# Norm means accumulated by TensorE, selections spread under attention, and reordered transfers in a two-layer inference step

### Which function is being tuned?

```python
h = rms_norm(x, g_mix[layer]) * (1 + sc1) + sh1        # shift, scale, gate = silu(c) @ w_ada + b_ada
y = ab_mixer(h) if layer % 2 == 0 else pool_mixer(h)
x = x + g1 * y
h = rms_norm(x, g_ffn[layer]) * (1 + sc2) + sh2
x = x + g2 * hier_moe(h)
```

### What does the change do?

**Norms.** PE multiplies each square block by the matrix of 1/1024 and adds up in PSUM, so the mean appears on all partitions; ACT takes the root from PSUM into `rstd`, its table loaded ahead by a tiny operation; DVE inverts 128x512 and 128x544 of it in place. Adds, row sums, diagonals, and the broadcast go away. In norms 0 and 2 ACT makes five of the squares and DVE three, and DVE adds three pairs, so PE takes five blocks. In norm 1 DVE keeps the running sum up to block 5 and PE takes the sum, block 6 and block 7. In norm 3 PE takes all eight, two after each of two pooling products, four after the sample products.

**Search.** The loop is written out; the bits are constants. An operation `ahead`, issued beside the counts, replaces the mask and the separate taking of the bit.

**Selections.** Only tiles 2 and 3 are done before attention; the others and the samples are done in four parts each (`select_mask`, with the operations of L1501 to L1512 split over `part`), one in each pair 8 to 27, and PE waits for the samples' mask ahead of sample attention.

**Transfers.** Segment 1 of the cache is gathered after the fifth tile of prompt attention, into a place of its own, and the loads of `w_out` wait for other counts. POOL issues the first gate and up loads when `dve_meta` is there, ahead of the token list. Ten of 18 row turns stand ahead of the rank products, five row copies ahead of the second Exp. Each token tile has its own place for the combining gathers, with five semaphores. SP loads `w_pool` and `state_pool` when the last expert product is issued, to places that the combine doesn't use.

The diff, cut:

```diff
+NORM_BANKS = ((0, 1, 2), (4, 5, 6), (0, 1, 2), (4, 5, 7))
+ACT_SQUARES = ((0, 2, 4, 6, 7), tuple(range(DT)), (0, 2, 4, 6, 7), tuple(range(DT)))
+SQ_ACT, SQ_DVE = (0, 5, 13, 18), (0, 4, 9, 13)
...
+def norm_chunks(n, samples=True):
+    a, b, c = NORM_BANKS[n]
+    return ((a, 0, 512), (b, 512, 1024)) + (((c, SEQ, TOK),) if samples else ())
+def pe_mean(pe, m, n, d, first=False, last=False, samples=True):
+    src = square_at(m, n, d)
+    for bank, at, end in norm_chunks(n, samples):
+        ins = pe.matmul(m.ps[:, bank, 0:end - at], m.ones, src[:, at:end], start=first, stop=last)
+    return ins
 def pe_norm(pe, m, s, n):
-    acc = square_at(m, n, 0)
-    pe.wait_ge(s["dve_sq"], SUMS[n])
-    for t in range(TT):
-        rows = tile_rows(t)
-        last = pe.matmul(m.ps[0:rows, 3, t:t + 1], acc[:, t * P:t * P + rows], m.ones[:, 0:1], start=True, stop=True)
+    pe.wait_ge(s["sq_ready"], SQ_ACT[n] + 1)
+    pe_mean(pe, m, n, 0, first=True)
+    for k, d in enumerate((1, 2, 4, 6)):
+        pe.wait_ge(s["dve_sq"], SQ_DVE[n] + k + 1)
+        last = pe_mean(pe, m, n, d, last=(d == 6))
     last.then_inc(s["pe_norm"], 1)
...
+def pe_norm_out(pe, m, s):
+    pe.wait_ge(s["dve_sq"], SQ_DVE[1] + 5)
+    pe_mean(pe, m, 1, 0, first=True)
+    for d in (6, 7):
+        pe.wait_ge(s["sq_ready"], SQ_ACT[1] + d + 1)
+        last = pe_mean(pe, m, 1, d, last=(d == 7))
+    last.then_inc(s["pe_norm"], 1)
+def pe_norm_block(pe, m, s, d):
+    pe.wait_ge(s["sq_ready"], SQ_ACT[3] + d + 1)
+    return pe_mean(pe, m, 3, d, first=(d == 0), last=(d == DT - 1), samples=False)
+def pe_norm_samples(pe, m, s):
+    pe.wait_ge(s["sq_ready"], SQ_ACT[3] + DT + 1)
+    for d in range(DT):
+        last = pe.matmul(m.ps[:, NORM_BANKS[3][2], 0:NS], m.ones, m.hT[:, d, SEQ:TOK], start=(d == 0), stop=(d == DT - 1))
...
-    act.wait_ge(s["pe_norm"], 2 * n + 1)
-    if n:
-        act.wait_ge(s["dve_diag"], n)
-    ch.go(act.activation(m.root[:, 0:TT - 1], m.ps[:, 3, 0:TT - 1], ACT.Sqrt, bias=m.eps))
-    ch.mark(act.activation(m.root[0:NS, TT - 1:TT], m.ps[0:NS, 3, TT - 1:TT], ACT.Sqrt, bias=m.eps[0:NS]), s["act_norm"], 2 * n + 1)
-    ch.join()
-    act.wait_ge(s["pe_norm"], 2 * n + 2)
-    ch.go(act.activation(m.rstd[:, 0:SEQ], m.ps[:, 0:2, :].rearrange("p b e -> p (b e)"), ACT.Copy))
-    ch.mark(act.activation(m.rstd[:, SEQ:TOK], m.ps[:, 2, 0:NS], ACT.Copy), s["act_norm"], 2 * n + 2)
+        ch.mark(act.activation(m.hT[:, :, SEQ:TOK], m.xT[:, :, SEQ:TOK], ACT.Square), s["sq_ready"], SQ_ACT[3] + DT + 1)
+    ch(act.activation(m.root[:, 0:1], m.eps, ACT.Sqrt))
+    act.wait_ge(s["pe_norm"], n + 1)
+    a, b, c = NORM_BANKS[n]
+    ch.mark(act.activation(m.rstd[:, 0:512], m.ps[:, a, :], ACT.Sqrt, bias=m.eps), s["act_norm"], 2 * n + 1)
+    ch.go(act.activation(m.rstd[:, 512:SEQ], m.ps[:, b, :], ACT.Sqrt, bias=m.eps))
+    ch.mark(act.activation(m.rstd[:, SEQ:TOK], m.ps[:, c, 0:NS], ACT.Sqrt, bias=m.eps), s["act_norm"], 2 * n + 2)
...
+    def square(d):
+        return dve.tensor_tensor(m.hT[:, d], m.xT[:, d], m.xT[:, d], ALU.mult)
+    def pair(d, squared, count):
+        dve.wait_ge(s["sq_ready"], SQ_ACT[n] + squared)
+        ch.mark(dve.tensor_tensor(m.hT[:, d], m.hT[:, d], m.hT[:, d + 1], ALU.add), s["dve_sq"], SQ_DVE[n] + count)
+    ch.mark(square(1), s["dve_sq"], SQ_DVE[n] + 1)
+    ch(square(3))
+    pair(2, 2, 2)
+    ch(square(5))
+    pair(4, 3, 3)
+    pair(6, 5, 4)
+def dve_norm(dve, ch, m, s, n, shift, gain):
+    for k, cols in ((1, slice(0, 512)), (2, slice(512, TOK))):
+        dve.wait_ge(s["act_norm"], 2 * n + k)
+        ins = dve.reciprocal(m.rstd[:, cols], m.rstd[:, cols])
...
-    ch.join()
+    if n:
+        following = 1 << (30 - n) if n < 31 else 0
+        ch.go(dve.tensor_scalar(v.ahead, v.cand[:, 0:7], (1 << (31 - n)) | following, None, ALU.bitwise_xor))
     dve.wait_ge(s["pe_cnt"], n + 1)
     ch.go(dve.tensor_scalar(v.sel[:, 6:7], m.ps[:, 0, 0:1], float(KEEP), None, ALU.is_ge))
+    ch.join()
     dve.wait_ge(s["act_cnt"], n + 1)
     ch(dve.tensor_tensor(v.sel[:, 0:6], v.cnt[:, 0:6], v.bound, ALU.is_le))
-    ch(dve.tensor_scalar(v.sel[:, 0:7], v.sel[:, 0:7], 31, 31, ALU.logical_shift_left, ALU.arith_shift_right))
...
-def decide_bit(dve, ch, m, s, v, n, bit, following):
-    ch.mark(dve.scalar_tensor_tensor(v.cand[:, 0:7], v.cur[:, 0:7], bit, v.flip[:, 0:7], ALU.bitwise_or, ALU.bitwise_xor), s["dve_cand"], n + 1)
-    ch.go(dve.tensor_scalar(following, bit, 1, None, ALU.logical_shift_right))
-    count_all(dve, ch, m, s, v, n)
-    ch(dve.scalar_tensor_tensor(v.cur[:, 0:7], v.sel[:, 0:7], bit, v.cur[:, 0:7], ALU.bitwise_and, ALU.bitwise_or))
...
-    with dve.Fori(0, 15) as i:
-        start = ch.enter(i, 16)
-        for k in range(2):
-            decide_bit(dve, ch, m, s, v, i * 2 + (k + 1), bits[k], bits[1 - k])
-        ch.leave(start, 16, 15)
-    decide_bit(dve, ch, m, s, v, 31, bits[0], bits[1])
-    ch(dve.tensor_tensor(v.cand[:, 0:7], v.cur[:, 0:7], v.flip[:, 0:7], ALU.bitwise_xor))
+    ch(dve.tensor_scalar(v.ahead, v.sel[:, 0:7], -1.0, None, ALU.add))
+    ch.mark(dve.tensor_scalar(v.cand[:, 0:7], v.ahead, 1 << 30, None, ALU.bitwise_xor), s["dve_cand"], 2)
+    for n in range(1, ROUNDS):
+        count_all(dve, ch, m, s, v, n)
+        ins = dve.scalar_tensor_tensor(v.cand[:, 0:7], v.sel[:, 0:7], 31 - n, v.ahead, ALU.logical_shift_left, ALU.bitwise_xor)
+        if n < ROUNDS - 1:
+            ch.mark(ins, s["dve_cand"], n + 2)
...
+    for i in (2, 3):
+        for part in range(4):
+            select_mask(dve, ch, m, s, i, part)
+def select_mask(dve, ch, m, s, i, part):
...
+        sp.wait_ge(s["pe_kv"], 4 if half else 4 * NCH - 4)
...
+            pool.wait_ge(s["dve_o"], 5)
+        if n == 2:
...
-    pe.wait_ge(s["dve_mask"], 7)
+    pe.wait_ge(s["dve_mask"], 1)
...
         turn_keys(half, 0)
+        pe.wait_ge(s["dve_mask"], 7)
...
+        if 4 * 2 <= n < 4 * 7:
+            select_mask(dve, ch, m, s, n // 4 + 2, n % 4)
...
+    turn_rows(0, HR_FIRST)
     pe.wait_ge(s["dve_steps"], step("dve_any", l))
...
+    turn_rows(HR_FIRST, 2 * TT)
...
+    copy_rows(0, HR_EXP)
     act.wait_ge(s["dve_steps"], step("dve_r_fine", l))
     ch.mark(act.activation(v.w1[2], v.w1[2], ACT.Exp), s["act_steps"], step("act_r_fine", l))
...
+    copy_rows(HR_EXP, 2 * TT)
...
-        act.wait_ge(s[f"g_in{t % 3}"], 32 * (3 * l + t // 3 + 1))
+        act.wait_ge(s[f"g_in{(t + 1) // 2}"], (64 if t else 32) * (l + 1))
...
-        sp.wait_ge(s["dve_steps"], step("dve_x", 0))
+        sp.wait_ge(s["pe_dn"], NTILE)
...
-    pool.wait_ge(s["dve_steps"], step("dve_tok", l))
-    pool.wait_ge(s["hr_out"], 16 * TT * (l + 1))
+    pool.wait_ge(s["dve_steps"], step("dve_meta", l))
...
+    at = entry(0)
+    pool.wait_ge(s["hr_out"], 16 * TT * (l + 1))
+    load_gate_up(pool, a, l, v.wb, *at, s["gb_in0"])
+    pool.wait_ge(s["dve_steps"], step("dve_tok", l))
...
-        if t >= 3:
-            pool.wait_ge(s["dve_yt"], TT * l + t - 2)
...
+    pe.wait_ge(s["dve_steps"], step("dve_x", 0))
     pe.wait_ge(s["pool_in"], 32)
...
+        if n in (7, 11):
+            for k in (n // 2 - 3, n // 2 - 2):
+                pe_norm_block(pe, m, s, k)
...
-    pe_norm(pe, m, s, 3)
+    for d in range(2 * (DT // 2 - 2), DT):
+        pe_norm_block(pe, m, s, d)
+    pe_norm_samples(pe, m, s)
...
-    for d in range(1, DT - 1):
-        add_square(dve, ch, m, s, 3, d)
```

146 lines of the change are left out of this document (66 added, 80 removed).

### What did one profiled run look like?

How to read it: one execution, slowest core, us unless ns; L and a number is a source line. 1 busy time by engine, 2 the same in 40 slices (tenths; PEclk the granted TensorE clock), 3 DMA queues, 4 the chain that set the end, 5 groups by cost and what they waited for, 6 DMA issues and landing times.

```text
span 2302.4 us, 28445 instructions
## 1 busy us (share of the span) xinstructions
PE 1723.1 (75%) x9013; PEld 894.2 (39%) x9014; DVE 1071.1 (47%) x2310; ACT 629.3 (27%) x976; POOL 233.8 (10%) x365
## 2 busy tenths in 40 slices
PE   2499997456875550997879967999963556999984
PEld 2264553344331110565546533333323223333324
DVE  2501224893637898773211262333325954333325
ACT  1301121002535660662220141212112322211212
POOL 0000000000130000002420002110011002111003
PEclk9699998667996565998789977999975767999995
DMA  5400001001136760005750027976642008887536
GB/s 209 163 0 2 4 6 30 9 8 27 37 110 251 269 220 27 1 2 184 256 188 0 2 87 272 306 252 219 200 159 73 4 2 289 305 288 253 183 126 226
DMA packets 128452, 302.29 MB, mean 131 GB/s; under 512 B 29245, under 2 KB 71737, under 8 KB 122185
## 3 DMA queue, kind: packets, MB, share of 16 engines
q1 hardware_dynamic: 86033, 148.29, 19.5%
q0 software_dynamic: 35392, 127.38, 16.1%
q10 hardware_dynamic: 6912, 25.17, 2.7%
HBM read 457.97 MB, written 40.20 MB: 216 GB/s over the span
## 4 chain that ended last, share of the span: by engine, by line
PE 42%; DVE 12%; DMA 5%; issue 3%; ACT 2%; POOL 1%; DVEq 0%; POOLq 0%; SPq 0%; ACTq 0%
PE ps L2047 14%; PE ps L2061 7%; PE ps L1759 5%; PE ps L2032 2%; DMA arena<-y_rows,slots 2%; DMA arena<-in_w_up_dram 1%; PE ps L1640 1%; PE ps L1989 1%; PE ps L1698 1%; PE ps L1650 1%; PE ps L1672 1%; DVE arena L2572 1%; DVE arena L1420 1%; DVE hT L564 1%; PE ps L2038 1%
## 5 line engine op out<-in xcount | busy, mean ns | idle before, releaser
L2047 PE MATMUL ps<-arena,hT 128*64 x768 | 345.4, 603 | 22.3 <-DVE arena L2287 16.8
L2048 PE MATMUL ps<-arena,hT 128*64 128x512 f32 x768 | 345.5, 603 | 0.0
L2287 DVE COPY arena<-arena 128x4096 f32 x48 | 110.1, 2294 | 249.9 <-PE ps L2048 224.4
L2047 PEld LDWEIGHTS ps<-arena,hT 128*64 128x64 f32 x768 | 102.5, 138 | 226.4 <-issue 226.4
L2061 PE MATMUL ps<-arena,hT 128*64 x384 | 179.7, 612 | 5.9 <-DVE arena L2295 5.9
L2062 PE MATMUL ps<-arena,hT 128*64 128x512 f32 x384 | 179.7, 612 | 0.0
L437 PE MATMUL ps<-arena,hT 128*128 128x512 f32 (+5 forms) x576 | 172.9, 462 | 1.2 <-ACT arena L522 1.2
L437 PEld LDWEIGHTS ps<-arena,hT 128*128 128x128 f32 (+1 forms) x576 | 93.6, 183 | 75.4 <-issue 70.4
L1759 PE MATMUL ps<-hT,arena 128*128 128x352 f32 x384 | 116.9, 468 | 2.6 <-DMA arena<-in_w_out_dram 2.6
L1403 ACT ACTIVATE arena<-arena,ints 128x768 f32<-128x768 f32 (+2 forms) x96 | 99.1, 1033 | 59.0 <-DVE ints L1450 46.8
L2048 PEld LDWEIGHTS ps<-arena,hT 128*64 128x64 f32 x768 | 102.6, 139 | 0.0
(11 more groups left out here) (473 smaller groups left out, 2924.4 us busy)
## 6 DMA issues: line engine op xcount, KB each, us to landing
arena<-in_w_gate_dram SPq DMA_DIRECT2D x48, 1024.0 KB
arena<-in_w_up_dram SPq DMA_DIRECT2D x48, 1024.0 KB
arena<-in_w_down_dram SPq DMA_DIRECT2D x48, 1024.0 KB
arena<-in_w_gate_dram POOLq DMA_DIRECT2D x48, 1024.0 KB
arena<-in_w_up_dram POOLq DMA_DIRECT2D x48, 1024.0 KB
arena<-in_w_down_dram POOLq DMA_DIRECT2D x48, 1024.0 KB
arena<-in_w_ada_dram SPq DMA_DIRECT2D x40, 1024.0 KB, 5.0
y_rows<-hT ACTq DMA_DIRECT2D x48, 512.0 KB, 6.1
```

Source lines behind the costliest of these rows:

```text
L2047: pe.matmul(ps[0:HP, 2 + k % 2, :], v.xt[:, k % 2, d, 0:HP], v.wa[:, bass.ds(slot + d * 512, 512)], start=(d == 0), stop=(d == DT - 1))
L2048: last = pe.matmul(ps[HP:P, 2 + k % 2, :], v.xt[:, k % 2, d, HP:P], v.wf[:, d * 512:d * 512 + 512], start=(d == 0), stop=(d == DT - 1))
L2287: mark(dve.tensor_copy(v.wf[:, 0:4096], v.wb[:, bass.ds(slot, 4096)]), s["dve_cg"], nth(i, k, 1) + base)
```

### How fast was the old version?

| | |
|---|---|
| median of 3 runs | 2301.22 us (2296.34 to 2301.26) |
| the profiled execution: its own time | 2304.09 us |
| its span, first to last instruction | 2302.4 us, 1.69 us around it |
| busy: PE, DVE, ACT, POOL | 1723.1, 1071.1, 629.3, 233.8 us |
| mean granted clock of PE | 0.837 of 2.4 GHz |
| HBM read and written | 457.97 and 40.20 MB |

### What did the forecast say?

PE's expert loops were taken as the bound, with gains between the large stages. Terms 23 + 17.5 + 13 + 7 + 1.5 + 9 + 8 = 79 us took the profiled 2304.1 to 2225, median 2222, range 2200 to 2250.

### Faster or slower?

The kernel now needs 3.0% less time.

The changed kernel takes 2230.41 us (median of 3 runs, 2225.61 to 2232.51), 0.9695 of the time before [0.9664, 0.9726]. The forecast was 2222 with a range from 2200 to 2250. The profiled execution took 2230.41 us, 73.7 less than the one before; 79 were forecast.

The account below looks back on a forecast made before the run.

Parts of the forecast that it names:

- Bound: Layer 0's expert loop: PE busy 280.7 of 289 us, left alone by the change; gains lie between the large stages.
- Norms: Four norms: multiplies start earlier by 4.5, 2.4, 12 (with the pool state) and 4 us, together 23.
- rival (a): Norms: wide reciprocals cost eight plain operations per column, 9.4 us per norm, 2.5 more four times: 2232; chance 0.10.
- Search: Threshold search, 31 rounds: 0.57 us less per round, taken as 17.5 us (12 to 22).
- rival (c): Search gets no shorter, since w_ada's loads and their products on PE set its pace: 2239.5; chance 0.10.
- Selections: Five selections, 34.5 us, move under attention into DVE's 18.5 us of slack: gain 13 us (0 to 18).
- Rival (b): Attention: DVE's slack comes in pieces and can't be used, so moving the selections wins nothing: 2235; chance 0.10.
- Cache gathers and `w_out`: Second segment's keys no longer 8.07 us late, gain 7 (2 to 8); out-projection's starting wait shrinks by 1.5 (0 to 2.6).
- Expert entry: Both expert entries: weights issued ahead of the row gather, rows 3 us later; gain 4.5 each, 9 us (4 to 14).
- Combining gathers: Both layers: gathers at 309 GB/s throughout, tail after the last gather unchanged; 4 us each, 8 (2 to 13).
- Rival (d): Attention: PE waits and the granted clock falls to 1.2 GHz, +97 us, 2319; decides from +79 on; chance 0.05.

Follow-up runs that it names:

- the kernel's second profile: The changed kernel run again with no edit: 2232.09 us, 0.9719 of the kernel before.
- the seven: Profiles with attention as in the changed kernel (its first, its unedited repeat, five edited runs): last count to last prompt product 186.4 to 192.7 us, mean 191.2.

### Why was the prediction right, and where it was not?

**Bound.** The reading that the expert loops stay as they are and that the time lies between the stages held: in the loop PE is busy for 290.97 of 298.00 us at a clock of 0.99.

**Norms, 23 forecast, 21.0 measured.** The price of a wide reciprocal was right, 3.35 and 3.49 us for the forecast 3.35 and 3.55, so rival (a) falls. Against a plain operation of 128x1056, 1.26 us here, a column of the reciprocal costs 6.5 ns rather than 1.2, a factor of 5.5. The page "VectorE: DVE Perf Modes" of the Trainium skill (Walkthrough, "First, the fixed hardware budget") names a repeat count of 8; eight plain passes would be 8 x 512 x 1.2 ns = 4.9 us, and the row shows 3.35, so here the trace does not agree with reading it so. The pool state gave what was forecast. Small misses: in norm 0 PE's blocks ended at 82.97 and not at 81.7. That was a slip in the sum, as two blocks at 3.65 us and three at 1.83 from 70.1 on end at 82.9. And in norm 3 they took 8.46 + 1.87 = 10.3 us where 8.3 were reckoned.

**Search, 17.5 forecast, 22.2 measured: mis-sized.** The kind of cost was right and rival (c) falls. The sum left out one of the operations that go. In the kernel before each round also prepared the next bit (L1451, 0.154 us); with constants for bits it is gone, 31 x 0.154 = 4.8 us, and 17.5 + 4.8 is 22.3. That this fits so well is in part luck, as other misses cancel. The edge of the loop is 6.4 us by the run of the old search written out, not 7.9, and the look-ahead xor (L1459, 165 ns) stands on DVE's path whole and not by half, 2.6 us more. Against that, two operations of 226 ns made room for one of 166, where the forecast took off one, 1.9 us; and some 2.6 us of gaps between the operations went too.

**Selections, 13 forecast, 10 measured in this pair of profiles.** The mechanism was the right one, and the size can't be told closer: set against the kernel's second profile the gain is 16.3 us, against the mean of the seven 11.5. Rival (b) falls, as attention does win, though the slack does come in pieces. What the forecast left out is one of the things queued behind the parts. It named the masks and maxima of a pair; the scaling of the weights (L1908) stands behind a part as well, and PE's wait for it grew by 7.6 us beside 15.3 for the maxima. The run with the selections one tile later shows that their place was worth nearly another 5.

**Cache gathers and `w_out`, 8.5 forecast, 10.3 measured.** The wait of 8.07 is gone, the next wait for values is 3.4 longer, as foreseen in kind. The 3.4 us that the turns of the keys seem to give, 297 ns each and not 316, are not shown to be the change's: the same code took 293 ns each in the run with the selections one tile later and 313 in that with the pool loads later. The whole stretch took 134.0 to 137.2 us in all runs with this edit, against 144.7 before.

**Expert entry, 9 forecast, 11 measured.** What is late next was named rightly: the gathered rows, and the copy behind their turns. The delay of the rows by the weights was 4.6 us, not 3, so the first product comes only 2.4 and 2.4 us earlier after the router, and not 4.5 each. The other 6.2 us of the 11 lie in the loops, where 3 to 4 us between two runs of equal code are no effect. By the means of the runs with either order on POOL, entry and loop gain some 3 and 6 us, so the forecast's 9 is about right, and its place, ahead of the first product, only in part.

**Combining gathers, 8 forecast, 1.7 measured, and -5.7 beside it: this step failed.** "The tail after the last gather stays" was wrong. The gathers did come 5 us sooner, but DVE then has more of its work left when they end, 5.8 us per pair with 0.8 of waiting, so the tail grew by 3.5. And the forecast weighed five semaphores as it would have weighed nine. The run with one per tile gets 3.6 and 2.5 us under the first profile of the kernel before; the run with the old stage shows that with pairs nothing was gained. In layer 0 the loads of `w_pool` and `state_pool`, costed at nothing, go out between the experts' last product and the store that the first gather waits for. They took 5.7 of the 8.3 us that their earlier issue gave in norm 2, where PE's wait fell from 11.62 to 3.32.

**Rival (d)** did not come as priced: from 850 to 1019 us, prompt attention with its start, the granted clock was 0.90 on the mean, far from the four fifths of a stretch at 0.5 from which that rival would have decided. A small part of it did come. From 936.57 to 1019.42 before the change PE was busy for 80.04 of 82.85 us at a clock of 1.00; the changed kernel's prompt attention, with PE busy for 133.38 of 159.60 us, had 0.92, and its repeat at 0.97 was 6.4 us shorter.

### What carries over to other kernels?

A transfer that is moved earlier takes its bandwidth from whatever is in flight there, so look at the one small store or gather that somebody waits for at the new place, and let the big load start behind it. When a stage's transfers get faster, price what the consumer has left at that moment, operation by operation, rather than the transfer's own gain. Count every operation of a round that a rewrite makes superfluous: the one left out of the list here was worth a quarter of the term. And before a few us are read from one pair of profiles, set the granted clocks of the two stretches side by side.

### What was not expected of the hardware?

- ScalarE's Abs_reciprocal_sqrt reads PSUM at the price of Sqrt, 0.69 us for 128x512, where DVE's reciprocal alone takes 3.35.
- The price of a wide reciprocal follows from one of 8 columns: 203 ns for 8 and 3352 ns for 512 are 6.25 ns per column.
- An indirect gather of 128 rows takes POOL 1.24 us from one issue to the next (1654.83, 1656.07 and so on), 22.6 us from the first of 18 issues to the last. With nothing to wait for, the gathers landed 26 us after the first issue: POOL's issue is close to being the pace.
- Prompt attention, with no edit to it, and the end of the selections ahead of it took 186.4 to 192.7 us in seven profiles, the out-projection 113.4 to 116.1. In the shortest and the longest of the seven the mean granted clock from the first to the last product of prompt attention was 0.97 and 0.92. A single profile can't tell an effect of 3 us in these stages.
